# g_mix multiplied into the raw panels of w_in on GpSimd, and a new order of the engines up to the third panel

## The diff under test

`g_mix` is no longer multiplied into the rows. It is loaded as one column of eight values per partition, and GpSimd multiplies it into each raw panel of `w_in` before the split; the panels of `w_pool_out` and `w_conv_out` are not multiplied. Rows of `w_in` and columns of `x` are now dealt to partitions as `(p k)` instead of `(k p)`, so that partition p holds eight consecutive rows, and the transposes read every eighth column. VectorE's normalisation becomes a multiplication by a scalar per row. ScalarE, VectorE and TensorE get a new order up to the third panel; the first product runs its three sets of matmuls one after the other, each with its own waits; the banks that the transposes use are dealt anew; 13 identity matmuls (8, 1, 2, 2) run in place of 16 (8, 1, 3, 4).

```diff
-        g_mix_b = at("g_mix_b", [P, D], F32, r_yp + (XS + XN) * D * 4)
...
+        g_mix_col = small("g_mix_col", [P, KD])
...
-        w_in_v = I["w_in"][0].rearrange("(k p) m -> p k m", p=P)
+        w_in_v = I["w_in"][0].rearrange("(p k) m -> p k m", p=P)
...
+        TURN_BANKS = ((0, 1), (2, 3), (4, 5), (1, 2), (4, 5), (6, 7), (2, 5), (6, 7), (2, 5))
+
         def turned(t, q, n):
 
-            bank = (2 * t if t < 3 else 1 if t == 3 else 6) + q
+            bank = TURN_BANKS[t][q]
...
+        GAINED = [m for m in range(NPAN) if PANELS[m][0] not in ("po", "co")]
...
                 if t == 0:
-                    sp.dma_start(g_mix_b[:], I["g_mix"][0].partition_broadcast(P)).then_inc(s_const, 16)
+                    sp.dma_start(g_mix_col[:], I["g_mix"][0].rearrange("(p k) -> p k", p=P)).then_inc(s_gmix, 16)
...
+            pool.wait_ge(s_gmix, 16)
+            for m in GAINED:
+                pool.wait_ge(s_w[slot_of(m)], 16 * load_count(m))
+                pool.tensor_tensor(w_raw[slot_of(m)][:], w_raw[slot_of(m)][:], g_mix_col[:].unsqueeze(2).to_broadcast((P, KD, P)),
+                                   ALU.mult).then_inc(s_wg, 1)
...
             def split_hi(m):
                 s, K = slot_of(m), depth(m)
-                act.wait_ge(s_w[s], 16 * load_count(m))
+                if m in GAINED:
+                    act.wait_ge(s_wg, GAINED.index(m) + 1)
+                else:
+                    act.wait_ge(s_w[s], 16 * load_count(m))
                 act.activation(w_hi[s][:, 0:K], w_raw[s][:, 0:K], ACT.Copy).then_inc(s_whi, 1)
...
-            for t in range(TILES):
+            act.activation(first_root[:], eps_rms, ACT.Sqrt)
+            def root(t):
                 n = P if t < TILES - 1 else LAST
                 act.wait_ge(s_x[t % XS], 16 * (t // XS + 1))
                 if t >= 1:
...
                 act.activation(rstd[0:n, t:t + 1], sumsq[0:n, t:t + 1], ACT.Sqrt, scale=1.0 / D, bias=eps_rms[0:n, :]).then_inc(s_std, 1)
-                if t == 6:
-                    act.wait_ge(s_ident, 2)
-                    grow(V, 0, 0, 0, HIST, ACT.Copy)
-                if t == 8:
-                    grow(U, GR - 1, 2, 0, PH, ACT.Copy)
-                    grow(V, 0, 0, 1, HIST, ACT.Copy)
-                if t >= 1 and t != 3:
-                    h_hi_copy(t - 1)
-                if t in (2, 3, 4):
-                    split_hi(t - 2)
-                if t == 2:
-                    h_hi_copy(2)
+
+            for t in range(3):
+                root(t)
+            h_hi_copy(0)
+            h_hi_copy(1)
+            split_hi(0)
+            h_hi_copy(2)
+            root(3)
+            split_hi(1)
+            root(4)
+            h_hi_copy(3)
+            split_hi(2)
+            root(5)
+            act.wait_ge(s_ident, 2)
+            grow(V, 0, 0, 0, HIST, ACT.Copy)
+            h_hi_copy(4)
+            h_hi_copy(5)
+            root(6)
+            h_hi_copy(6)
+            root(7)
+            grow(U, GR - 1, 2, 0, PH, ACT.Copy)
+            h_hi_copy(7)
+            root(8)
+            grow(V, 0, 0, 1, HIST, ACT.Copy)
             act.wait_ge(s_evA, EV_A[(0, 1)])
             act.activation(V[:, 0, HIST:HIST + 2 * CH], V[:, 0, HIST:HIST + 2 * CH], ACT.Sigmoid).then_inc(s_sig, 1)
             h_hi_copy(TILES - 1)
...
-            dve.wait_ge(s_const, 16)
-            for t in range(TILES):
+            def normed(t):
                 n = P if t < TILES - 1 else LAST
                 dve.wait_ge(s_std, t + 1)
                 dve.reciprocal(rstd[0:n, t:t + 1], rstd[0:n, t:t + 1]).then_inc(s_rstd, 1)
                 dve.wait_ge(s_rstd, t + 1)
                 if t >= XN:
                     dve.wait_ge(s_xT, t - XN + 1)
-                dve.scalar_tensor_tensor(out=xn[0:n, t % XN, :], in0=xs[0:n, t % XS, :], scalar=rstd[0:n, t:t + 1],
-                                         in1=g_mix_b[0:n, :], op0=ALU.mult, op1=ALU.mult).then_inc(s_xn, 1)
-                if t >= 1 and t != 3:
-                    h_lo_split(t - 1)
-                if t in (2, 3, 4):
-                    split_lo(t - 2)
-                if t == 2:
-                    h_lo_split(2)
-            h_lo_split(TILES - 1)
+                dve.tensor_scalar(xn[0:n, t % XN, :], xs[0:n, t % XS, :], rstd[0:n, t:t + 1], None, ALU.mult).then_inc(s_xn, 1)
+
+            for t in range(3):
+                normed(t)
+            h_lo_split(0)
+            split_lo(0)
+            h_lo_split(1)
+            h_lo_split(2)
+            normed(3)
+            split_lo(1)
+            normed(4)
+            h_lo_split(3)
+            split_lo(2)
+            normed(5)
+            h_lo_split(4)
+            h_lo_split(5)
+            for t in (6, 7, 8):
+                normed(t)
+                h_lo_split(t)
             dve.memset(hT[:, 2 * HT:].bitcast(F32), 0.0)
             split_lo(3)
...
+            BANKS_FREE = (2, 3, 3, 5, 6, 7)
+
             def turn(t):
                 n = P if t < TILES - 1 else LAST
                 pe.wait_ge(s_xn, t + 1)
-                if t >= 5:
-                    pe.wait_ge(s_hlo, t)
+                if t >= 3:
+                    pe.wait_ge(s_hlo, BANKS_FREE[t - 3])
+                rows = xn[0:n, t % XN, :].rearrange("r (p k) -> r k p", k=KD)
                 for k in range(KD):
-                    op = pe.transpose(turned(t, k // 4, n)[:, k % 4, :], xn[0:n, t % XN, k * P:(k + 1) * P], ident[0:n, 0:n])
+                    op = pe.transpose(turned(t, k // 4, n)[:, k % 4, :], rows[:, k, :], ident[0:n, 0:n])
                 op.then_inc(s_xT, 1)
...
+            def very_first():
+
+                out = ps[:, bank_of(0, 0), 0:CH]
+                pe.wait_ge(s_hhi, 3)
+                pe.wait_ge(s_hlo, 1)
+                for k in range(KD):
+                    pe.matmul(out, w_hi[0][:, k, :], h_hi[:, k, 0:CH], start=(k == 0), stop=False)
+                pe.wait_ge(s_wlo, 1)
+                for k in range(KD):
+                    pe.matmul(out, w_lo[0][:, k, :], h_hi[:, k, 0:CH], start=False, stop=False)
+                pe.wait_ge(s_hlo, 3)
+                for k in range(KD):
+                    op = pe.matmul(out, w_hi[0][:, k, :], h_lo[:, k, 0:CH], start=False, stop=(k == KD - 1))
+                op.then_inc(s_mm, 1)
+
             pe.wait_ge(s_ident, 1)
             keep_running(7, 8)
             turn(0)
             keep_running(7, 1)
             turn(1)
-            keep_running(7, 3)
+            keep_running(7, 2)
             turn(2)
-            keep_running(7, 4)
-            first_panels(0, 0)
+            keep_running(7, 2)
+            very_first()
             turn(3)
+            first_panels(1, 0)
             turn(4)
-            first_panels(1, 0)
             turn(5)
             first_panels(2, 0)
             turn(6)
```

More of the change, by code:

```diff
@@ L153, in build @@
         inv_cnt = small("inv_cnt", [P, 16])
-        columns = small("columns", [P, 3])
-        eps_ln, pad_row, pad_add = (columns[:, c:c + 1] for c in range(3))
+        columns = small("columns", [P, 4])
+        eps_ln, pad_row, pad_add, eps_rms = (columns[:, c:c + 1] for c in range(4))
         sumsq = small("sumsq", [P, TILES])
         rstd = small("rstd", [P, TILES])
-        eps_rms = small("eps_rms", [P, 1])
+        g_mix_col = small("g_mix_col", [P, KD])
         h2 = at("h2", [P, 2, D], F32, r_w)
@@ L269, in build @@
         ps = ctx.enter_context(nc.psum_tensor("ps", [P, 8, 512], F32))
-        s_const = sem("s_const")
+        s_gmix = sem("s_gmix")
+        s_wg = sem("s_wg")
         s_x = [sem(f"s_x{b}") for b in range(XS)]
@@ L715, in _ @@
                                base=0, pattern=[[-1, P]], channel_multiplier=1).then_inc(s_ident, 1)
-            pool.memset(eps_rms[:], RMS_EPS).then_inc(s_eps, 1)
+            pool.memset(eps_rms, RMS_EPS).then_inc(s_eps, 1)
             pool.memset(U[:, :, 0:PH], 0.0)
@@ L860, in _ @@
             act.wait_ge(s_eps, 1)
-            act.activation(first_root[:], eps_rms[:], ACT.Sqrt)
-            for t in range(TILES):
+            act.activation(first_root[:], eps_rms, ACT.Sqrt)
+            def root(t):
                 n = P if t < TILES - 1 else LAST
@@ L1072, in exponentials @@
                 act.activation(ex[:], ex[:], ACT.Exp).then_inc(s_re, 1)
-                act.activation(sumsq[:, 0:1], eps_rms[:], ACT.Silu)
+                act.activation(sumsq[:, 0:1], eps_rms, ACT.Silu)
             def x_turned(it):
@@ L1157, in tail @@
                 act.activation(end_diag[:], ident[:], ACT.Copy, scale=wts[:, END, 1:2]).then_inc(s_wd, 1)
-                act.activation(sumsq[:, 0:1], eps_rms[:], ACT.Sqrt)
+                act.activation(sumsq[:, 0:1], eps_rms, ACT.Sqrt)
                 for i, t in enumerate(TAIL[:-1]):
@@ L1174, in tail @@
                 act.wait_ge(s_fa, len(ADDED) + 2)
-                act.activation(rstd[:, END:END + 1], sumsq[:, END:END + 1], ACT.Sqrt, scale=1.0 / D, bias=eps_rms[:]).then_inc(s_fs, 1)
```

(1 more changed line is left out.)

## What the kernel has to compute

```python
h = rmsnorm(x, g_mix)                 # x * rsqrt(mean(x*x) + 1e-6) * g_mix
z = h @ w_in                          # 1024 x 3584: pool input, GLU input, two gates
v = ga * sigmoid(gb)
y_pool = pool_mixer(u_pool) @ w_pool_out      # trailing means over 2/4/8/16 rows
y_conv = conv_module(v) @ w_conv_out          # depthwise conv of width 31, LayerNorm, swish
merged = sigmoid(gate_pool) * y_pool + sigmoid(gate_conv) * y_conv
x = x + merged @ w_out
x = x + hier_moe(rmsnorm(x, g_ffn))           # top group of 4, top 2 of its 8 experts
y = rmsnorm(x, g_final)
```

## Baseline

| what | value |
|---|---|
| time, median of 3 runs | 920.9 us (920.24 to 921.09) |
| span of the profiled execution | 920.3 us |
| TensorE busy, share of the span | 900.6 us (98%) |
| VectorE busy | 694.5 us (75%) |
| ScalarE busy | 468.1 us (51%) |
| GpSimd busy | 117.2 us (13%) |
| products of the panels (matmuls with `w_hi` on `hT`) | 328.4 us of TensorE in 1344 matmuls |
| normalisation of a row block on VectorE | 1.28 us |

### Its profile

The page is one execution under the profiler, slowest core; times in us unless marked ns, Lnnn a source line. Parts: engine busy times, 40 slices in busy tenths (PEclk is TensorE's granted clock), DMA queues, the critical chain, the costliest instruction groups (busy, mean ns, idle before and its releaser), DMA issues. The chain is left out here.

```text
span 920.3 us, 13424 instructions
## 1 busy us (share of the span) xinstructions
PE 900.6 (98%) x4983; PEld 787.3 (86%) x4983; DVE 694.5 (75%) x914; ACT 468.1 (51%) x678; POOL 117.2 (13%) x123
## 2 busy tenths in 40 slices
PE   8999999999999999999999999899999999999995
PEld 6999999999999999999988888677777777777762
DVE  5648797777887877637831336799999999999977
ACT  6712311221111118842410324598988898888855
POOL 0000000030000000000000003423232323232210
PEclk9999999999999999999999999899999999999999
DMA  9020111111120311102431475599999999999868
GB/s 304 18 69 24 46 46 46 36 35 35 46 58 24 92 46 47 36 25 67 159 90 48 172 286 205 185 402 407 422 422 421 422 423 422 421 422 420 329 202 338
DMA packets 75122, 177.56 MB, mean 193 GB/s; under 512 B 9240, under 2 KB 46616, under 8 KB 62777
## 3 DMA queue, kind: packets, MB, share of 16 engines
q1 hardware_dynamic: 65849, 152.05, 44.1%
q0 software_dynamic: 9216, 24.75, 7.0%
HBM read 159.98 MB, written 22.47 MB: 198 GB/s over the span
## 5 line engine op out<-in xcount | busy, mean ns | idle before, releaser
L1821 PE MATMUL ps<-hT,w_hi 128*128 128x352 f32 x1344 | 328.4, 325 | 0.8 <-DVE hT L1185 0.8
L1821 PEld LDWEIGHTS ps<-hT,w_hi 128*128 128x128 f32 x1344 | 235.1, 188 | 1.8 <-DVE hT L1185 1.2
L1821 PE MATMUL ps<-hT,w_lo 128*128 128x352 f32 x672 | 218.0, 324 | 0.0
L1629 DVE TENSOR_TENSOR wgu_lo<-wgu,wgu_hi 128x1024 fp32r<-128x1024 f32 x128 | 151.0, 1221 | 7.7 <-ACT wgu_hi L1055 7.6
L1258 DVE SCALAR_TENSOR_TENSOR C<-V,w_dw,C 128x1086 f32<-128x1086 f32 x120 | 154.7, 1342 | 0.3
L1055 ACT ACTIVATE wgu_hi<-wgu 128x1024 fp32r<-128x1024 f32 x124 | 124.6, 1058 | 2.9 <-PE ps L2100 2.9
L1821 PEld LDWEIGHTS ps<-hT,w_lo 128*128 128x128 f32 x672 | 125.9, 187 | 0.0
L2095 PE MATMUL ps<-wgu_hi,XT_hi 128*104 128x512 f32 x256 | 103.3, 403 | 0.2
L2096 PE MATMUL ps<-wgu_lo,XT_hi 128*104 128x512 f32 x256 | 101.3, 396 | 0.0
L1192 DVE TENSOR_TENSOR w_lo<-w_raw,w_hi 128x1024 fp32r<-128x1024 f32 (+1 forms) x44 | 45.2, 1027 | 57.8 <-ACT w_hi L852 57.8
L1994 PE MATMUL ps<-wo_hi,hT 128*128 128x512 f32 x272 | 87.9, 399 | 0.0
(11 more groups left out here) (278 smaller groups left out, 1402.6 us busy)
## 6 DMA issues: line engine op xcount, KB each, us to landing
wgu<-in_w_gate SPq DMA_DIRECT2D x32, 1024.0 KB, 10.0
wgu<-in_w_up SPq DMA_DIRECT2D x32, 1024.0 KB, 12.4
wdn<-in_w_down SPq DMA_DIRECT2D x32, 1024.0 KB, 12.7
w_raw<-in_w_in SPq DMA_DIRECT2D x28, 512.0 KB, 3.9
yy<-YK SPq DMA_DIRECT2D x16, 512.0 KB, 7.0
xs<-in_x_prompt SPq DMA_DIRECT2D x8, 512.0 KB, 7.4
wo_raw<-in_w_out SPq DMA_DIRECT2D x8, 512.0 KB, 4.3
xr<-in_x_prompt SPq DMA_DIRECT2D x16, 256.0 KB, 2.7
```

The costliest lines, as they stand in the source:

```text
L1629: dve.tensor_tensor(wgu_lo[u][:, :, PIECES[j], :], wgu[u][:, :, PIECES[j], :], wgu_hi[j][:].bitcast(F32), ALU.subtract).then_inc(s_gl, 1)
L1821: op = pe.matmul(ps[:, bank_of(m, c), 0:CH], a[s][:, k, :], r[:, k, c * CH:(c + 1) * CH], start=(k == 0 and q == 0), stop=(k == K - 1 and ...
```

## Forecast, written ahead of the run

The prediction took TensorE, busy 98% of the span, as the bound. Of 3.9 us gained by the third panel's start, 3.7 should reach the end: 920.9 - 3.7 = 917.2 us, between 915.6 and 919.6.

## On the chip

The kernel needs nearly the same time, 0.33% more.

The change made the kernel slower: 923.99 us against 920.87 (medians of six runs each), a ratio of 1.0033 with a 95% interval of 1.0022 to 1.0043, or 3.1 us. The profiled execution of the change took 922.41 us, the fastest of its six, so its trace shows less than the median's loss; its span is 920.3 us, that of before to a tenth.

What follows compares the result with a forecast made beforehand.

Steps and rivals of the forecast that it cites:

- Later panels have over 10 us of slack for 2.6 us of GpSimd, so the gain should reach the end almost whole: After the third panel: GpSimd's multiplies fit the panels' slack and TensorE is the limit, so 3.7 us reach the end.
- A gain of 3.9 us at the third panel: Start-up: TensorE starts the third panel near 25.8 us instead of 29.67, 3.9 us gained.
- The first product: Start-up: TensorE's first real product starts near 15.0 us, against 17.48 before, on the high terms alone.
- panel 0's landing: Start-up: panel 0 of w_in lands near 10 us, an estimate, and is multiplied by 12.6.
- The product ended at 20.6 instead of 18.9: Start-up: the first product should end near 18.9 us instead of 21.5, about 2.6 us earlier.
- block 5, forecast to be normalised by 24.6 us: Start-up, VectorE: block 5 is normalised by 24.6 us, as the transposes reach it.
- the broadcast's load: Start-up: VectorE's first normalisation no longer waits until 6.90 us for broadcast g_mix; its 512 KB load leaves the queue.
- The wait of 1.56 us for block 4: Start-up: TensorE's 1.56 us wait for block 4's low half, after the second panel, goes away.
- 2.6 us for a multiply, from 1308 ns for half the size: Each raw w_in panel: one added GpSimd multiply of 128x1024, estimated at 2.6 us from 1308 ns for 128x512.
- The named way to a slower kernel (multiplies of 5 us, fewer fillers, a fallen clock, 923 us): Start-up: some 5 us multiplies beside VectorE delay panels 0 to 2, TensorE idles, its clock falls; 923 us; slower: 0.06.

## Afterwards

### Why the prediction was wrong

The main cause of the slowdown: GpSimd's multiplies hold up VectorE, and VectorE did not have that much slack in front of the convolution's LayerNorm. Twelve of the 124 taps of the depthwise convolution (VectorE's multiply-adds over all rows) lost 1.64 us each (19.7 us in all), the last tap ended at 341.7 us instead of 338.6, and TensorE, which had not waited for the LayerNorm's first sum, waited 2.7 us for it. Shown by two runs from either side: the kernel before with such multiplies done as idle work, used by nobody, went from 921.33 to 924.01 us and waited 1.6 us at that sum; the changed kernel with each multiply from panel 4 on replaced by fifty one-column memsets (1.73 us) had no such wait and took 920.36 us against 921.47 for the kernel before.

**"Later panels have over 10 us of slack for 2.6 us of GpSimd, so the gain should reach the end almost whole": the step that failed.** The panels did have slack enough: with a step of 1.73 us kept and its work taken away the wait was gone. But a panel's readiness was the wrong thing to look at. The multiply also takes VectorE's time, which the forecast counted as free: VectorE's tap sequence, about 270 us long, ended only 1.0 us early before (VectorE's part of the LayerNorm's sum was ready at 339.9, and TensorE took it up at 340.9 without waiting). The prediction did not weigh the taps, 154.7 us of VectorE that all have to end before that one sum, and VectorE's busy share of 75% over the span hid how tight that stretch is.

**A gain of 3.9 us at the third panel: mis-sized.** It was 1.2 us (28.50 against 29.67), and 0.8 by the middle of the mixing. The first product came as forecast, at 15.24 us for a forecast 15.0, although panel 0's landing was put near 10 us without a row behind it and came at 10.78. The product ended at 20.6 instead of 18.9, mainly because the low split of panel 0, which takes 1.22 us alone, took 2.51 beside a multiply. The third panel came late because block 5, forecast to be normalised by 24.6 us, was so only at 27.5: its normalisation began at 25.3 and took 2.20 us beside a multiply where the others take 0.75. With all multiplies replaced by memsets the third panel started at 26.49 us, with none at all at 24.29, and these kernels took 918.36 and 916.9 us. So the part of the reasoning about the broadcast's load (VectorE starts at 5.87 instead of 6.90 us) and the earlier first product was right. The wait of 1.56 us for block 4 went, as forecast, but one of 1.15 us for block 5's normalisation came in its place; only without multiplies was there none. What the forecast had at nothing is VectorE's loss beside each multiply.

**2.6 us for a multiply, from 1308 ns for half the size: right, and a little high.** It took 1.90 us where nothing else held it, 2.38 on average. **The named way to a slower kernel (multiplies of 5 us, fewer fillers, a fallen clock, 923 us)** had nearly the time by luck. It set VectorE beside the multiply, but as what makes the multiply long, while it was VectorE that lost: the multiplies were short, the first product came on time, and the granted clock of the profiled run was 0.997, against 0.994 before.

**What stays open.** After the LayerNorm's sum TensorE is 2.2 to 2.6 us behind the two traces of before; the medians differ by 3.1. About 0.6 us more, by estimate, lies outside the span, before the first instruction or after the last (time less span: 1.4 to 1.6 us in other executions of the kernel before, 1.9 to 2.2 after). The changed kernel without any multiply has it too, so the multiplies are not needed for it; what brings it stays open. So does the rest of the loss with the multiplies as idle work: 2.7 us in the times, 1.8 at the sum. When ScalarE multiplied in GpSimd's place, the taps were whole and the kernel was still 1.3 us slower than before (922.59 against 921.33): ScalarE's 2.44 us per panel delayed the splits, and TensorE waited 1.3 us at the same sum. Moving the work off GpSimd is not free either.

### What to carry to other kernels

Before work is put on an idle GpSimd, list what VectorE does in the same stretch: a VectorE operation with its operands in SBUF that meets a multiply there can lose most of its length (here 1.64 us for a tap, 1.45 for a normalisation, of a multiply's 1.90). An engine's slack must be read at the point that has to be met (here one sum at 340 us), not from its busy share, and VectorE's order makes any split that waits hold up all that stands behind it. To price such a step, run it once as idle work in the kernel before and once as a step of about the same length that touches little; together they tell what the step takes from another engine from what its length costs.

### What the hardware showed that was not expected

Where VectorE's taps met a multiply on GpSimd, the two did not share time, they took turns. In the timeline of the change a multiply began at 307.61 us, beside three taps:

```profile
302.04 2.98 POOL L731 TENSOR_TENSOR w_raw<-w_raw,g_mix_col 128x1024 f32<-128x1024 f32 x1 [26.41 <-DMA w_raw<-in_w_in]
...
303.18 1.38 DVE L1347 TENSOR_TENSOR M<-S,ps 128x352 f32<-128x352 f32 x3
...
307.29 5.50 DVE L1292 SCALAR_TENSOR_TENSOR C<-V,w_dw,C 128x1086 f32<-128x1086 f32 x3
...
307.61 2.77 POOL L731 TENSOR_TENSOR w_raw<-w_raw,g_mix_col 128x1024 f32<-128x1024 f32 x1 [2.59 <-DMA w_raw<-in_w_in]
```

The same rows with memsets in the multiplies' place:

```profile
302.68 1.38 DVE L1354 TENSOR_TENSOR M<-S,ps 128x352 f32<-128x352 f32 x3
...
305.36 3.87 DVE L1299 SCALAR_TENSOR_TENSOR C<-V,w_dw,C 128x1086 f32<-128x1086 f32 x3
```

Three taps take 5.50 us instead of 3.87 (one of them was held, and each of the twelve taps that were held took 2.98 to 3.00 us instead of 1.34), while the multiply's own row grows from 1.90 to 2.77 us: by the lengths, it waited for the tap in progress, and the next tap then waited for it. Three products with an operand in PSUM take 1.38 us either way, beside a multiply or not. Memsets of one column left the taps with two operands (1345 ns on average) and the low split (1.23 us) alone, but held up VectorE's operations with one tensor and a scalar: a normalisation of 0.75 us took 1.72 within a row of 50 memsets.

The Trainium skill, "SBUF — State Buffer", section "SBUF: two separate sides", says that VectorE and GpSimd share one pair of ports under an exclusive lock, kept for a whole instruction, and that VectorE needs it in its two-port modes, or with two inputs in SBUF against a GpSimd operation that reads SBUF. The traces agree in each of the three cases: 2.98 us for a tap beside a multiply, 1.23 for a split beside memsets, 1.72 for a normalisation beside memsets (if that one runs in a two-port mode, for which its 0.75 us against the 1.22 of a split of the same size speaks). That a row of 50 short memsets holds VectorE for 0.97 us, many times the 34 ns from one memset to the next, is shown here and not stated there.
